# A decoder block on 8 cores: where own tiles are normalised among the key products, and where a retention head's outputs are turned back

## The diff under test

Four things are moved; nothing is computed otherwise.

1. Among the key steps an own tile has three places of its own in each five key steps: "sq" (ACT squares) after the first, "nm" (DVE normalises) after the third, "tp" (PE turns) after the fifth. For tiles below 10 nothing changes.
2. `ret_side` is cut in two lists. The first has kt, sc, kv and y in another order: the first y comes after all three sc, and four states are made ahead of it instead of three. The second has the six zt, which are woven among the six g products that follow (for head 7 behind the rest, in the same list).
3. `BT[0]` gets memory of its own and is loaded during the retention; `BT[7]` is issued before `zT`; the first half of `gds` is written before `BT[1]`, the second behind the x1 writes. The rotation's scratch `ra, rb` changes place.
4. The last tile's turning stands after six up products instead of four.

```diff
-        BT = [AA.alloc(F32, [128, 3, 256]) for _ in range(2)]
+        BT = [carve(A_t, 98624, F32, [128, 3, 256]), AA.alloc(F32, [128, 3, 256])]
...
-        for j in range(4):
-            for tt in range(8):
-                start_plan.append(("key", j, tt))
-                if tt % 4 == 3 and n < 16:
-                    start_plan.append(("tp", n))
-                    n += 1
+        for i in range(32):
+            j, tt = i // 8, i % 8
+            start_plan.append(("key", j, tt))
+            n = 10 + i // 5
+            if n < 16 and i % 5 in (0, 2, 4):
+                start_plan.append(({0: "sq", 2: "nm", 4: "tp"}[i % 5], n))
...
-            out = [("kt", h, 0), ("sc", h, 0), ("kt", h, 1), ("kv", h, 0), ("sc", h, 1), ("kv", h, 1), ("kt", h, 2),
-                   ("kv", h, 2), ("sc", h, 2), ("y", h, 0), ("kv", h, 3), ("kv", h, 4), ("y", h, 1), ("kv", h, 5),
-                   ("kv", h, 6), ("zt", h, 0, 0), ("y", h, 2), ("zt", h, 0, 1), ("kv", h, 7), ("y", h, 3),
-                   ("zt", h, 1, 0), ("zt", h, 1, 1), ("y", h, 4), ("zt", h, 2, 0), ("zt", h, 2, 1)]
+            order = ("kt0 sc0 kv0 kt1 kv1 sc1 kv2 kt2 kv3 sc2 y0 kv4 y1 kv5 kv6 y2 kv7 y3 y4",
+                     "zt00 zt01 zt10 zt11 zt20 zt21")[which]
...
-            att_plan += woven(a, ret_side(2 * r - 1)) if r else a
-            att_plan += ret_main("g", 2 * r) + [("mod", 4 * r), ("mod", 4 * r + 1)]
+            g = ret_main("g", 2 * r)
+            att_plan += woven(a, ret_side(2 * r - 1, 0)) + woven(g, ret_side(2 * r - 1, 1)) if r else a + g
+            att_plan += [("mod", 4 * r), ("mod", 4 * r + 1)]
             att_plan += ret_main("v", 2 * r) + [("s0", 2 * r)]
-            att_plan += woven(ret_main("v", 2 * r + 1), ret_side(2 * r)) + [("s0", 2 * r + 1)]
-            att_plan += ret_main("g", 2 * r + 1) + [("mod", 4 * r + 2), ("mod", 4 * r + 3)]
+            att_plan += woven(ret_main("v", 2 * r + 1), ret_side(2 * r, 0)) + [("s0", 2 * r + 1)]
+            att_plan += woven(ret_main("g", 2 * r + 1), ret_side(2 * r, 1)) + [("mod", 4 * r + 2), ("mod", 4 * r + 3)]
...
-                return out[:4] + [("tp", 8)] + out[4:]
+                return out[:6] + [("tp", 8)] + out[6:]
...
-            for h in range(8):
+            sp.wait_ge(*E.on("later", 7))
+            sp.dma_start(out=gds[0].rearrange("c p -> p c"), in_=modc[:, 2, :],
+                         allow_slow_non_contiguous=True).then_inc(*E.up("gates_out", "gates_out", 0, by=16))
+            for h in range(1, 8):
                 if h >= 2:
                     sp.wait_ge(*E.on("biased", h - 2, "halo", 0))
-                if h == 7:
-                    sp.wait_ge(*E.on("free", "proj", 3, "k", 1, 4))
-                    sp.wait_ge(*E.on("full", "proj", 3, "v", 15, 0))
-                    sp.dma_start(out=zT, in_=zTs.rearrange("a p t -> p a t")).then_inc(
-                        *E.up("zT_in", "zTload", by=16))
                 sp.dma_start(out=BT[h % 2], in_=din["bt"][h]).then_inc(*E.up("bt%d_in" % (h % 2), "BT", h, by=16))
```

More of the change, by code:

```diff
@@ L300, in write_program @@
         Sb = AA.alloc(BF16, [128, 9, 256])
+        ra, rb = (AA.alloc(F32, [128, 342]) for _ in range(2))
         assert AA.off <= RB
@@ L306, in write_program @@
         zst = [AA.alloc(BF16, [128, 2, STR]) for _ in range(2)]
-        ra, rb = (AA.alloc(F32, [128, 342]) for _ in range(2))
+        assert AA.off <= 98624
         pairbuf = []
@@ L436, in ret_main, with ret_side @@
             return [("rp", it, q) for it in items for q in range(4)]
-        def ret_side(h):
-            out = [("kt", h, 0), ("sc", h, 0), ("kt", h, 1), ("kv", h, 0), ("sc", h, 1), ("kv", h, 1), ("kt", h, 2),
-                   ("kv", h, 2), ("sc", h, 2), ("y", h, 0), ("kv", h, 3), ("kv", h, 4), ("y", h, 1), ("kv", h, 5),
-                   ("kv", h, 6), ("zt", h, 0, 0), ("y", h, 2), ("zt", h, 0, 1), ("kv", h, 7), ("y", h, 3),
-                   ("zt", h, 1, 0), ("zt", h, 1, 1), ("y", h, 4), ("zt", h, 2, 0), ("zt", h, 2, 1)]
-            return out
+        def ret_side(h, which):
+            order = ("kt0 sc0 kv0 kt1 kv1 sc1 kv2 kt2 kv3 sc2 y0 kv4 y1 kv5 kv6 y2 kv7 y3 y4",
+                     "zt00 zt01 zt10 zt11 zt20 zt21")[which]
+            return [(e.rstrip("0123456789"), h) + tuple(int(c) for c in e if c.isdigit()) for e in order.split()]
         qparts = [(i * 342, 342) for i in range(3)]
@@ L1508, in sync_program @@
             sp.dma_start(out=rotS, in_=din["rotS"]).then_inc(*E.up("rotS_in", "rotS", by=16))
+            sp.wait_ge(*E.on("MT"))
+            sp.dma_start(out=BT[0], in_=din["bt"][0]).then_inc(*E.up("bt0_in", "BT", 0, by=16))
             for h in range(8):
@@ L1515, in sync_program @@
             sp.wait_ge(*E.on("zsout", 7))
-            for h in range(8):
+            sp.wait_ge(*E.on("later", 7))
+            sp.dma_start(out=gds[0].rearrange("c p -> p c"), in_=modc[:, 2, :],
+                         allow_slow_non_contiguous=True).then_inc(*E.up("gates_out", "gates_out", 0, by=16))
+            for h in range(1, 8):
                 if h >= 2:
                     sp.wait_ge(*E.on("biased", h - 2, "halo", 0))
-                if h == 7:
-                    sp.wait_ge(*E.on("free", "proj", 3, "k", 1, 4))
-                    sp.wait_ge(*E.on("full", "proj", 3, "v", 15, 0))
-                    sp.dma_start(out=zT, in_=zTs.rearrange("a p t -> p a t")).then_inc(
-                        *E.up("zT_in", "zTload", by=16))
-                sp.dma_start(out=BT[h % 2], in_=din["bt"][h]).then_inc(*E.up("bt%d_in" % (h % 2), "BT", h, by=16))
-            sp.wait_ge(*E.on("later", 31))
-            for i, sec in enumerate((2, 5)):
-                sp.dma_start(out=gds[i].rearrange("c p -> p c"), in_=modc[:, sec, :],
-                             allow_slow_non_contiguous=True).then_inc(
-                    *E.up("gates_out", "gates_out", by=16))
-            sp.wait_ge(*E.on("gates_out"))
+                sp.dma_start(out=BT[h % 2], in_=din["bt"][h]).then_inc(*E.up("bt%d_in" % (h % 2), "BT", h, by=16))
+            sp.wait_ge(*E.on("free", "proj", 3, "k", 1, 4))
+            sp.wait_ge(*E.on("full", "proj", 3, "v", 15, 0))
+            sp.dma_start(out=zT, in_=zTs.rearrange("a p t -> p a t")).then_inc(*E.up("zT_in", "zTload", by=16))
+            sp.wait_ge(*E.on("gates_out", 0))
             sp.wait_ge(*E.on("full", "m", "ya", 7, 1, 2))
@@ L1552, in sync_program @@
                 sp.wait_ge(*E.on("x1out", t))
+            sp.wait_ge(*E.on("later", 31))
+            sp.dma_start(out=gds[1].rearrange("c p -> p c"), in_=modc[:, 5, :],
+                         allow_slow_non_contiguous=True).then_inc(*E.up("gates_out", "gates_out", 1, by=16))
+            sp.wait_ge(*E.on("gates_out", 1))
             sp.wait_ge(*E.on("full", "tp", 2, 8, 3))
```

23 lines of the change are left out of this document (13 added, 10 removed).

## The computation

```python
h = rms_norm(x, norm1_g) * (1 + scale1) + shift1
qa, ka, va, qr, kr, vr, gr, ga_logit, gb_logit = split(h @ w_in)
ya = moba_attention(rms_norm(qa), rms_norm(ka), va, rel_bias) @ w_attn_br
qr, kr = rotary(qr), rotary(kr) * 128 ** -0.5
# retention, per head and chunk n:
#   scores = (q k^T) * inner_decay;  state_{n+1} = decay * state_n + k^T v
#   y = scores @ v + (q * q_decay) @ state_n
yr = (head_group_norm(retention(qr, kr, vr)) * silu(gr)) @ w_ret_br
x = x + gate1 * ((sigmoid(ga_logit) * ya + sigmoid(gb_logit) * yr) @ w_o)
h2 = rms_norm(x, norm2_g) * (1 + scale2) + shift2
u = causal_depthwise_conv(h2 @ w_up);  x = x + gate2 * ((silu(u_gate) * u_val) @ w_down)
```

## Baseline

| What | us |
|---|---|
| Median of 3 runs (2872.16 to 3231.25) | 2879.68 |
| Profiled execution, whole | 2881.18 |
| Span of its slowest core (core 5) | 2879.6 |
| Spans of the 8 cores | 2854.8 to 2879.6 |
| PE busy on core 5 | 2518.7 (87% of the span) |
| DVE busy / ACT busy on core 5 | 1209.1 / 832.9 |
| Mean granted TensorE clock, core 5 | 0.955 |

### Profiler output for the unedited kernel

How to read it: one execution, slowest core, us unless ns; L and a number is a source line. 1 busy time by engine, 2 the same in 40 slices (tenths; PEclk the granted TensorE clock), 3 DMA queues, 4 the chain that set the end, 5 groups by cost and what they waited for, 6 DMA issues and landing times.

```text
span 2879.6 us, 53525 instructions; the slowest of 8 cores (2854.8 to 2879.6 us)
## 1 busy us (share of the span) xinstructions
PE 2518.7 (87%) x20536; PEld 1890.3 (66%) x20536; DVE 1209.1 (42%) x2700; ACT 832.9 (29%) x1647; POOL 111.5 (4%) x201
## 2 busy tenths in 40 slices
PE   1268988878789699997899999797999999999999
PEld 1155575757576476775566667784666666678888
DVE  1245525252523366665512121565555555541111
ACT  2253232323234355463311110243333333320000
POOL 1000000000000000000000000000000000000000
PEclk9989998889999799998899999898999999999999
DMA  9972255454554524437345554254343443456563
GB/s 205 210 160 30 45 82 87 76 87 83 91 87 80 92 48 80 74 66 116 40 79 88 96 88 97 97 159 99 64 89 68 80 76 72 86 102 128 122 125 85
DMA packets 65828, 269.10 MB, mean 93 GB/s; under 512 B 8492, under 2 KB 31020, under 8 KB 38444
## 3 DMA queue, kind: packets, MB, share of 16 engines
q0 software_dynamic: 34128, 199.27, 41.2%
q1 hardware_dynamic: 31456, 66.41, 7.7%
HBM read 443.91 MB, written 21.01 MB: 161 GB/s over the span
## 4 chain that ended last, share of the span: by engine, by line
PE 77%; DMA 9%; DVE 9%; issue 2%; ACT 2%; another core or an unknown queue 1%; DVEq 0%; ACTq 0%; POOL 0%; SPq 0%; POOLq 0%
PE ps L578 33%; PE ps L889 11%; PE ps L665 6%; PE ps L687 6%; DMA slab<-w_ada 4%; PE ps L682 4%; PE ps L657 3%; PE ps L849 2%; PE ps L619 2%; PE ps L633 2%; DMA A<-xw 2%; PE ps L804 2%; PE ps L787 1%; DMA x1s<-A 1%
## 5 line engine op out<-in xcount | busy, mean ns | idle before, releaser
L578 PE MATMUL ps<-hT,slab 128*128 128x342 bf16 (+1 forms) x5568 | 817.1, 309 | 22.5 <-DVE hT L1232 17.1
L578 PEld LDWEIGHTS ps<-hT,slab 128*128 128x128 bf16 x5568 | 541.5, 97 | 296.7 <-issue 23.4
L889 PE MATMUL ps<-slab,A 128*128 128x256 bf16 x2816 | 307.6, 273 | 0.0
L889 PEld LDWEIGHTS ps<-slab,A 128*128 128x128 bf16 x2816 | 275.5, 98 | 31.9
L1474 ACT ACTIVATE hT<-ps,C 128x342 f32<-128x342 f32 (+1 forms) x264 | 168.0, 636 | 394.9 <-PE ps L578 298.7
L1230 DVE SCALAR_TENSOR_TENSOR hT<-ps,C,hT 128x342 f32<-128x342 f32 (+1 forms) x264 | 151.3, 573 | 266.0 <-ACT hT L1474 240.0
L665 PE MATMUL ps<-hT,slab 128*128 128x342 bf16 (+1 forms) x1216 | 253.8, 341 | 1.1 <-DVE A L1080 1.1
L687 PE MATMUL ps<-hT,slab 128*128 128x342 bf16 x1536 | 248.8, 318 | 1.2 <-DVE A L994 1.2
L687 PEld LDWEIGHTS ps<-hT,slab 128*128 128x128 bf16 x1536 | 151.6, 100 | 76.5 <-issue 1.7
L1419 ACT ACTIVATE A<-ps,C 128x512 bf16<-128x512 f32 (+1 forms) x216 | 143.4, 670 | 192.9 <-DVE ps L1123 138.3
L1055 DVE SCALAR_TENSOR_TENSOR A<-A,ps 128x342 f32<-128x342 f32 x96 | 49.1, 511 | 279.8 <-PE ps L578 275.6
(11 more groups left out here) (131 smaller groups left out, 2573.8 us busy)
## 6 DMA issues: line engine op xcount, KB each, us to landing
slab<-w_in POOLq DMA_DIRECT2D x56, 1024.0 KB, 10.9
slab<-w_ada POOLq DMA_DIRECT2D x48, 1024.0 KB, 19.5
slab<-w_up POOLq DMA_DIRECT2D x44, 1024.0 KB, 8.1
A<-xw SPq DMA_DIRECT2D x16, 1024.0 KB, 14.7
slab<-w_down POOLq DMA_DIRECT2D x16, 1024.0 KB, 9.1
A<-xw SPq DMA_DIRECT2D x9, 912.0 KB
x1s<-A SPq DMA_DIRECT2D x9, 912.0 KB
slab<-w_ret_br POOLq DMA_DIRECT2D x8, 1024.0 KB, 9.0
```

Source lines behind the costliest of these rows:

```text
L578: i = pe.matmul(ps[:, 0:w], sl[:, kc, m * 128:(m + 1) * 128], rhs(kc), start=kc == 0, stop=kc == nk - 1)
L889: i = pe.matmul(psb[t][:, 0:256], actT[:, kc, t * 128:(t + 1) * 128], sl[:, kk, :], start=kc == 0, stop=kc == NFC - 1)
```

## A guess before measuring

PE was taken to bound the kernel, with waits in key steps, retention and merge. 25 + 29 + 23 + 14 + 0.7 = 92 us less than 2881.2 gave 2789, by the median 2788; 8 in 10 within 2760 to 2823.

## Timing with the edit

The kernel now needs 2.8% less time.

The changed kernel takes **2795.2 us** (median of four runs, 2791.9 to 2806.2) against 2879.7 before. The ratio is 0.972, with a 95% interval of 0.968 to 0.976: 2.8% faster. The forecast was 2788. The profiled execution took 2793.3 us.

The account below looks back on a forecast made before the run.

Parts of the forecast that it names:

- Key steps: Key stretch: six waits for DVE's normalisation fall from 3.68 to 1.3 us, stretch 72.8 against 98.0, 25 us less.
- Even heads: Retention, heads 0, 2, 4, 6: state waits 5.2 us in place of 10.4; 7.2 us less per head, 29 for four.
- Odd heads: Retention, heads 1, 3, 5: DVE nearly the bound; q, k and g take 57.9 us, 7.8 less per head, 23 for three.
- Tables and merge: Merge: the last table no longer waits for zT; core 5 gains 12 to 21 us, the metric 14, core 0 nothing.
- The gate writes: The gds writes: first hidden even at 46.2 us to landing; second among the w_up slabs costs nothing.
- Last tile: Up products: six instead of four before the turned tile, PE 4.7 us sooner, but nothing gained; ends 2 more, 4.7 less.
- Head 7: End of head 7: DVE still waits 19.4 us for the zTs write; BT[0] lying ready saves only 0.7 us.
- the state waits stay: Rival, retention: two of three state waits keep their size, 26 us in place of 52; 2824 in all, 12%.
- the clock turns it slower: Rival: more, shorter waits keep PE from 2.4 GHz and the retention runs at the low clock level; 4%.
- The waits go almost wholly: Rival: only a third of the counted 5.2 and 9.4 us of waits per head stays, 28 us more gained, 2760; 14%.
- zT is later than the table was: Rival, merge: PE reaches zT sooner and slab loads crowd it, 10 us on the slowest core, 2798; within the forecast's spread.

Follow-up runs that it names:

- the two kernels that have ACT's halves: Changed kernel with ACT normalising a step y only after the next state copy: 2776.6 us; the same with the second gate write behind the ninth up pair: 2766.9 us.
- the runs beyond the change: Changed kernel plus, singly or together, ACT's late y halves, the late second gate write, zt among the first 20 g quarters: 2749.1 us with all three.
- the last one: Changed kernel with ACT's late y halves, the second gate write behind the ninth up pair and zt among the first 20 g quarters: 2749.1 us, ratio 0.945.

## Review

### Why the prediction was right or wrong

**Right** in the verdict and, by the sum, near: 2788 against 2795, 7 us off in 85. That it is so near is in part luck: the retention gave 4 to 6 us less than forecast, the second gate write cost 7 where nothing was forecast, and the merge gave some 10 more, and these partly made up for each other.

- *Key steps.* Forecast 25, measured 25.1 by stage and 23 by the run with them undone. Six waits of 1.3 were forecast; on core 1 five are 1.22 to 1.26 and the first is 0.19. The walk through the group was right.
- *Even heads.* Forecast for the side 25.9 us with waits of 1.1, 2.0 and 2.1; measured 25.3 with 1.29, 1.50 and 2.45, the same sum of 5.2 although none of the three is. Given back among g: forecast 2.0, measured 16.95 - 13.93 = 3.0. The 13.93 is the same stretch of the kernel before, from g's first matmul to the mod. So 6.8 per head and not 7.2.
- *Odd heads.* The waits were 1.24, 3.28, 0.90, 0.43, 1.40 and 1.00, 8.3 in all against 9.4 forecast, yet q, k and g took 60.5 us and not 57.9. PE's busy time is 52.2; I had 48.5 with 2 of it for the clock. This is the mis-sized term: the granted clock is 0.92 there, and busy time beyond the work at full clock is 5.7 us, not 2. The base was off too. I took g of head 0, 14.1 us, for that of head 1, and had 65.7 before; up to the mod it is, on core 5 before:

```profile
432.60:499.48 66.88, 53.67 (x356) 35.52 (x353) 39.11 (x95) 13.45 (x33) 1.59 (x3) 0.85 0.49 86
```

  So 6.4 less per head and not 7.8. Four times 6.8 and three times 6.4 are 46.4; the stretch gave 46.2 on core 1 and 47.8 on core 5, where I had 52.
- *Tables and merge.* The step failed. I took the 4104 KB load ahead of the table for the whole cause, and core 0, which had no table wait, to gain nothing and become the slowest. In the run with the table behind that load again no wait came back and the time was the same; in the run with the table early and the gate writes back, 6 to 15 us came back on every core, without a table wait. The table wait on core 5 needed both, the load ahead and the gate writes beside it. What core 0 lost, it lost with the gate writes alone, and it gained 17.2. The size, 14 on the metric, was too small for the merge itself (24.7 on core 5). And "core 0 becomes the slowest" read a property of a core out of one trace, where it is that of the core ahead or behind in its pair.
- *The gate writes.* I asked only what they might do to the core that issues them, and found the first well hidden at 46 us, which it was: it landed after 12.5 to 18.4 us on cores 0, 1 and 4, and DVE waited for no table behind it. The second, now behind the x1 stores, I priced at nothing, since the slabs on that core had slack. Its price is 7 us on the neighbour: the run that puts it off brings all cores but one to 35.3 or less. As they stand, the moves in SP's queue are worth 5 us; with the second write put off, the two kernels that have ACT's halves differ by some 10 in the median (2776.6 and 2766.9, on different chips). The rule that I had weighed beside it, in the Trainium skill, "DMA: Bandwidth & Descriptors", section "Rules for kernel authors" (a strided last dimension lowers to one descriptor per element), holds in this trace: 2070 packets under 512 B on core 0 in the 15 us window. What I failed to ask was whom those packets hurt.
- *Last tile.* Nothing forecast, and the run with it undone shows nothing that can be told.
- *Head 7.* DVE's wait for the zTs write stayed, 19.6 us on core 5 for 19.4, and on core 1:

```profile
889.85 0.09 DVE L1071 MEMSET A<- 128x32 bf16 x1 [18.88 <-DMA zTs<-A]
```

Of the rivals, "the state waits stay" was excluded by the first traces, "the clock turns it slower" by a mean that rose from 0.91 to 0.94 on core 5 (0.95 on core 1). The row that I set against the latter, four keys in 7.15 us behind a wait of 3.68, was the better case: of the four-key groups behind such waits in the kernel before, others took 8.8 to 9.2. "The waits go almost wholly" is what the runs beyond the change approach: 28.6 us of waits (core 5) are left in the retention's window of the last one, and its time is 11 us below that rival's 2760. "zT is later than the table was" isn't seen on any core.

### What to carry to other kernels

When a transfer is moved, ask not only what it costs its own core but also what the other core of the pair is doing just then; a write of single elements belongs where neither has a store or load that someone waits for. When a small wait is taken out of dense matmul work, count its length and look at the granted clock around it: here that gave from a third of the wait to a bit more than the wait on top. Where one long step on an in-order engine stands ahead of a short copy that another engine needs, moving the step helps, and splitting it helped further (15 us of waits here). And when a wait "behind" a large transfer is priced, ask how long the transfer takes when nothing crowds it: the wait may need two causes, and then moving either one away ends it.

### What the hardware showed that was not expected

A DMA of 8 KB in 2048 single elements took 11.2 us to land when little else ran on its core, and for eight of them the pair's other core wrote at 0 to 66 GB/s in place of 131 to 218. In the merge, beside 4104 KB loads, such a write took 44.9 and 64.0 us on core 3 of the run with the gates back; a table's landing went from 40.4 (behind the load alone) to 66.5, and the load's own from 32.7 to 35.0 us in the changed kernel to 55.3 to 62.9 on cores 1, 3, 5 and 6 of that run. The Trainium skill, "HBM Reference", in its section "Specifications (TRN2)", says that the two cores of a domain share its bandwidth. The traces agree on who disturbs whom: in all four pairs of the changed kernel it is the pair's other core. Its number is another matter: 8 KB over 11 us is under 1 GB/s, so it is not bandwidth that core 0 took from core 1, and what it is instead the runs don't show.
